# Input projection of a decoder layer: weight chunks of 2 k tiles by 512 columns instead of 4 by 256

## The diff under test

In the phases Q, KV, R and G a chunk is now 2 k tiles by 512 columns, still 512 KB, in rows of 2 KB, and eight chunks make a wide group that fills both accumulators: the left 256 columns go to accumulator 0, the right 256 to accumulator 1. TensorE multiplies the left half of chunk j, then the right half of chunk j - 1; at the end of a group the right half of the last chunk follows. The slot counts as multiplied after the right half. The left accumulator's end has a semaphore of its own. The last retention results, of which one was emitted inside the loop's last two chunks, are now emitted after the loop or in the first two chunks of the next iteration. Three semaphores of the side work are merged in one, and the side work of phase Q moves from chunks 3 to 6 to chunks 7 to 10.

```diff
+WIDE = 512
+SLOT = KT * NC
-        raw = place("raw", [P, RING, KT, NC], F32)
+        raw = place("raw", [P, RING, SLOT], F32)
...
+        def wide_group(w, col, rhs, n_tiles, ready=None):
+
+            return [Chunk(piece(w, col, k, 2, WIDE), rhs, k, 2, (0, 1), k == 0, k + 2 == n_tiles, ready and ready(k + 2), WIDE)
+                    for k in range(0, n_tiles, 2)]
...
-                for i in range(per // NC):
-                    out += group(w_in, col(start, per, i * NC), h, DT, i % 2, ready=ready)
+                for i in range(per // WIDE):
+                    out += wide_group(w_in, col(start, per, i * WIDE), h, DT, ready=ready)
...
-        phG = Phase(plan, 4, sum((group(w_in, col(g0, 512, i * NC), h, DT, n) for i in range(2) for n, g0 in enumerate((GR, GF))), []))
+        phG = Phase(plan, 4, sum((wide_group(w_in, col(g0, 512, 0), h, DT) for g0 in (GR, GF)), []))
...
+        def half_done(eng, ph, it, j, n):
+
+            if n == 0:
+                eng.wait_ge(S["first_half"], ph.wide_group(it, j) + 1)
+            else:
+                group_done(eng, ph, it, j)
...
+            def half(ph, it, j, a):
+
+                c, n, s = ph.chunks[j], ph.number(it, j), j % RING
+                xh, xl = c.rhs
+                hi, lo = ring_slot(whi, c, s), ring_slot(wlo, c, s)
+                if c.first:
+                    pe.wait_ge(free[a], ph.group(it, j, a) + 1)
+                if c.ready:
+                    pe.wait_ge(S[c.ready[0]], c.ready[1])
+                pe.wait_ge(S["hi_made"], n + 1)
+                for t in range(c.n_kt):
+                    for m in range(2):
+                        w = hi[:, t, (a * 2 + m) * P:(a * 2 + m + 1) * P]
+                        mm(acc[a][:, m, 0:T], w, xh[:, c.kt0 + t, :], start=c.first and t == 0, stop=False)
+                        mm(acc[a][:, m, 0:T], w, xl[:, c.kt0 + t, :], start=False, stop=False)
+                pe.wait_ge(S["lo_made"], n + (RING + 1))
+                for t in range(c.n_kt):
+                    for m in range(2):
+                        last = mm(acc[a][:, m, 0:T], lo[:, t, (a * 2 + m) * P:(a * 2 + m + 1) * P], xh[:, c.kt0 + t, :],
+                                  start=False, stop=c.last and t == c.n_kt - 1)
+                if a == 1:
+                    last.then_inc(S["multiplied"], 1)
+                elif c.last:
+                    last.then_inc(S["first_half"], 1)
 
             def multiply(ph, it, j):
                 c, n, s = ph.chunks[j], ph.number(it, j), j % RING
+                if c.cols == WIDE:
+                    half(ph, it, j, 0)
+                    if not c.first:
+                        half(ph, it, j - 1, 1)
+                    if c.last:
+                        half(ph, it, j, 1)
+                    return
...
-                if j == 3:
+                if j == 7:
                     forget_logits()
                     side_rows()
...
                 if phQ.chunks[j].last:
-                    group_done(act, phQ, 0, j)
-                    i0, ac = j // 4 * 2, phQ.chunks[j].acc
-                    A(qT8[:, i0:i0 + 2, :], acc2(ac), ACT.Copy, scale=QS).then_inc(free[ac], 1)
...
+                    for ac in (0, 1):
+                        half_done(act, phQ, 0, j, ac)
+                        i0 = j // 8 * 4 + ac * 2
+                        A(qT8[:, i0:i0 + 2, :], acc2(ac), ACT.Copy, scale=QS).then_inc(free[ac], 1)
...
-                        rope(phR, it, j, (rk2, rk2, rq2, rq2)[g][:, g % 2, :, :])
+                        for ac in (0, 1):
+                            rope(phR, it, j, ac, (rk2, rq2)[j // 8][:, ac, :, :])
                     sample_step(phR.number(it, j))
-                    if it and j == 1:
-                        ret_result(it - 1, 1)
...
+                    if it and j < 2:
+                        ret_result(it - 1, j)
...
-                        ret_result(it, 0)
-                    if j == 31:
-                        ret_result_lo(it, 0)
+            ret_result(1, 0)
             ret_result(1, 1)
+            ret_result_lo(1, 0)
             ret_result_lo(1, 1)
```

More of the change, by code:

```diff
@@ L106, with __init__ @@
 class Chunk:
-    def __init__(self, src, rhs, kt0, n_kt, acc, first, last, ready=None):
+    def __init__(self, src, rhs, kt0, n_kt, accs, first, last, ready=None, cols=NC):
         self.src, self.rhs, self.kt0, self.n_kt = src, rhs, kt0, n_kt
-        self.acc, self.first, self.last, self.ready = acc, first, last, ready
+        self.accs, self.acc, self.first, self.last, self.ready = accs, accs[0], first, last, ready
+        self.cols, self.size = cols, n_kt * cols
 class Phase:
@@ L121, in __init__ @@
         self.group0 = list(plan["groups"])
-        self.per = [sum(c.first for c in chunks if c.acc == a) for a in (0, 1)]
+        self.per = [sum(c.first for c in chunks if a in c.accs) for a in (0, 1)]
+        self.wide0, self.n_wide = plan["wide"], sum(c.last for c in chunks if c.cols == WIDE)
+        plan["wide"] += iters * self.n_wide
         plan["chunks"] += iters * len(chunks)
@@ L128, in number, with group, wide_group, size @@
         return it * len(self.chunks) + (self.chunk0 + j)
-    def group(self, it, j):
-        acc = self.chunks[j].acc
-        before = sum(c.first for c in self.chunks[:j + 1] if c.acc == acc) - 1
+    def group(self, it, j, acc=None):
+        acc = self.chunks[j].acc if acc is None else acc
+        before = sum(c.first for c in self.chunks[:j + 1] if acc in c.accs) - 1
         return it * self.per[acc] + (self.group0[acc] + before)
-    def n_kt(self, j):
-        return self.chunks[j % len(self.chunks)].n_kt
+    def wide_group(self, it, j):
+        return it * self.n_wide + (self.wide0 + sum(c.last for c in self.chunks[:j]))
+    def size(self, j):
+        return self.chunks[j % len(self.chunks)].size
 class Chain:
@@ L192, in after @@
             return (made[name][0] + made[name][1] + 31) // 32 * 32
-        raw = place("raw", [P, RING, KT, NC], F32)
-        whi = place("whi", [P, RING, KT, NC], F32R)
-        wlo = place("wlo", [P, RING, KT, NC], F32R)
+        raw = place("raw", [P, RING, SLOT], F32)
+        whi = place("whi", [P, RING, SLOT], F32R)
+        wlo = place("wlo", [P, RING, SLOT], F32R)
         hT_hi = place("hT_hi", [P, DT, T], F32R)
@@ L323, in layer_kernel @@
         page_in = [sem(f"page_in{i}") for i in range(PAGES)]
[L324 to L326 removed]
+        names = """hi_made lo_made multiplied first_half act_step dve_step ident_in cst_in parrows_in wff_in bf_in ptab_in p_in
+          cst_par xn_made xn_act_made xn_scale xs_var x_std xT_ps lf_made wff_hi wff_made side_ps h_made h_hi h_lo ln_std lsg_abs lsg_ln logf_made
+          p_hi p_made past_in decay_ps f_evac f_q_sb q_stored f_ktok_ps f_ktok_sb f_score_ps f_score_sb f_exp
           f_prob f_probT_ps f_probT_sb f_vtok_ps f_vtok_sb f_o_ps f_o_hi f_o_lo f_store_k f_store_v f_decay lfd_made
@@ L339, in layer_kernel, with piece @@
         W = {k: a[k] for k in ("w_in", "w_ret_proj", "w_fox_proj", "w_out", "w1", "w3", "w2", "w_pg", "w_pe")}
-        def piece(w, col, kt0, n_kt):
+        def piece(w, col, kt0, n_kt, n_cols=NC):
             def src(it):
-                return w[kt0 * P:(kt0 + n_kt) * P, ds(col(it), NC)].rearrange("(t p) n -> p t n", p=P)
+                return w[kt0 * P:(kt0 + n_kt) * P, ds(col(it), n_cols)].rearrange("(t p) n -> p t n", p=P)
             return src
@@ L351, in group, with ring_slot @@
                 n = min(KT, n_tiles - k)
-                out.append(Chunk(piece(w, col, kt_row0 + k, n), rhs, k, n, acc_i, k == 0, k + n == n_tiles,
+                out.append(Chunk(piece(w, col, kt_row0 + k, n), rhs, k, n, (acc_i,), k == 0, k + n == n_tiles,
                                  ready and ready(k + n)))
             return out
-        plan = {"chunks": 0, "groups": [0, 0]}
+        def wide_group(w, col, rhs, n_tiles, ready=None):
+            return [Chunk(piece(w, col, k, 2, WIDE), rhs, k, 2, (0, 1), k == 0, k + 2 == n_tiles, ready and ready(k + 2), WIDE)
+                    for k in range(0, n_tiles, 2)]
+        def ring_slot(tile, c, s):
+            return tile[:, s, 0:c.size].rearrange("p (t n) -> p t n", t=c.n_kt)
+        plan = {"chunks": 0, "groups": [0, 0], "wide": 0}
         RQ, RK, RV, RG, FQ, FK, FV, FF = (1024 * i for i in range(8))
@@ L413, in load @@
                 sp.sem_inc(S["sp_step"], 1)
-                sp.dma_start(raw[:, j % RING, 0:c.n_kt, :], src).then_inc(raw_in[j % RING], 16)
+                sp.dma_start(ring_slot(raw, c, j % RING), src).then_inc(raw_in[j % RING], 16)
             def stream(ph):
@@ L460, in split_hi @@
         def split_hi(act, ph, it, j):
-            n, s, k = ph.number(it, j), j % RING, ph.n_kt(j)
+            n, s, k = ph.number(it, j), j % RING, ph.size(j)
             act.wait_ge(raw_in[s], slot_uses(ph, it, j) * 16)
             act.wait_ge(S["multiplied"], n + 1)
```

(100 more changed lines are left out.)

2 lines of the change are left out of this document (1 added, 1 removed).

## The computation

```python
def branch_inputs(h, w_in, b_f, pos):
    z = h @ w_in                       # (264, 2048) @ (2048, 11272)
    rq, rk, rv, rg, fq, fk, fv, ff, gr, gf = jnp.split(z, cuts, axis=-1)
    rq = rope(...); rk = rope(...) * (DK_R ** -0.5)
    ...

def trunk_layer(h, p, pos, attend, ...):
    rq, rk, rv, fq, fk, fv, logf, gr, gf = branch_inputs(...)
    o_r, s_new, o_f = attend(...)      # retention with states, attention over 64 cached pages
    o_r = group_norm(o_r) * silu(rg)
    mix = (sigmoid(gr) * (o_r @ w_ret_proj) + sigmoid(gf) * (o_f @ w_fox_proj)) @ w_out
    x1 = layer_norm(ALPHA * h + mix)
    ffn = (silu(x1 @ w1) * (x1 @ w3)) @ w2
    ple = sigmoid(x1 @ w_pg) * (p @ w_pe)
    return layer_norm(ALPHA * x1 + ffn + ple)
```

## Where the time went without the edit

| | before |
|---|---|
| time, median of 3 | 1911.34 us |
| span of the profiled execution | 1911.3 us |
| TensorE busy | 1778.5 us (93%) |
| VectorE busy, ScalarE busy | 1021.1 us, 783.9 us |
| weight split on ScalarE (L464), one | 1038 ns |
| weight split on VectorE (L469), one | 1201 ns |
| copy of an accumulator on ScalarE (L1108, L989, L1040), one | 0.61 us |
| DMA packets of the whole kernel | 325701, of which 300544 from 512 B to under 2 KB |
| w_in chunks, issue to landing, median | 6.5 us |
| TensorE waiting for the updated state (L810 behind L1482), 515 to 684 us | 25.8 us in 4 waits |

### Profiler output for the unedited kernel

How to read it: one execution, slowest core, us unless ns; L and a number is a source line. 1 busy time by engine, 2 the same in 40 slices (tenths; PEclk the granted TensorE clock), 3 DMA queues, 4 the chain that set the end, 5 groups by cost and what they waited for, 6 DMA issues and landing times.

```text
span 1911.3 us, 38145 instructions
## 1 busy us (share of the span) xinstructions
PE 1778.5 (93%) x14262; PEld 1717.2 (90%) x14262; DVE 1021.1 (53%) x2118; ACT 783.9 (41%) x918; POOL 116.2 (6%) x196
## 2 busy tenths in 40 slices
PE   4789999999969789999979999999999999999996
PEld 3679989989868678999969999999999999999995
DVE  4236677576656645566565544444444444445454
ACT  4234343433433434443344455555433343343333
POOL 3000111111112111000000000000000000000000
PEclk9889999999988889999989999999999999999998
DMA  5265878788689999555515555555555655555551
GB/s 150 60 192 170 270 229 303 263 287 315 216 307 345 317 314 303 187 176 185 178 50 187 178 180 181 180 179 179 175 178 179 187 176 177 183 178 169 178 180 46
DMA packets 325701, 386.44 MB, mean 202 GB/s; under 512 B 23552, under 2 KB 300544, under 8 KB 325464
## 3 DMA queue, kind: packets, MB, share of 16 engines
q1 hardware_dynamic: 296336, 287.74, 48.4%
q0 software_dynamic: 26272, 95.57, 13.8%
q10 hardware_dynamic: 2992, 1.79, 0.3%
HBM read 371.21 MB, written 13.84 MB: 201 GB/s over the span
## 4 chain that ended last, share of the span: by engine, by line
PE 75%; DMA 8%; DVE 6%; issue 4%; SPq 3%; ACT 3%; POOLq 1%; ACTq 1%; POOL 0%; DVEq 0%
PE acc L535 23%; PE acc L540 23%; PE acc L536 23%; DMA stateS<-in_state_ret 3%; DMA out_ret_state_sample<-stateS 2%; SPq L426 1%; DMA page<-in_cache_v 1%; SPq L427 1%; DVE pagesum L1310 1%; DVE stateS L1482 1%; PE X L871 1%; DVE wlo L469 1%; ACT whi L464 1%; DMA raw<-in_w_in 1%; PE X L654 1%
## 5 line engine op out<-in xcount | busy, mean ns | idle before, releaser
L469 DVE TENSOR_TENSOR wlo<-raw,whi 128x1024 fp32r<-128x1024 f32 (+1 forms) x552 | 658.5, 1201 | 719.7 <-ACT whi L464 713.3
L464 ACT ACTIVATE whi<-raw 128x1024 fp32r<-128x1024 f32 (+1 forms) x552 | 568.8, 1038 | 712.6 <-PE acc L540 635.6
L535 PE MATMUL acc<-x_hi,whi 128*128 128x264 f32 x1664 | 415.5, 285 | 10.5 <-DVE x_lo L1621 6.8
L536 PE MATMUL acc<-x_lo,whi 128*128 128x264 f32 x1664 | 414.8, 285 | 0.0
L535 PE MATMUL acc<-hT_hi,whi 128*128 128x264 f32 x1408 | 374.2, 299 | 23.5 <-ACT whi L464 23.5
L536 PE MATMUL acc<-hT_lo,whi 128*128 128x264 f32 x1408 | 364.3, 292 | 0.0
L535 PEld LDWEIGHTS acc<-x_hi,whi 128*128 128x128 f32 x1664 | 313.6, 188 | 11.6 <-issue 7.2
L536 PEld LDWEIGHTS acc<-x_lo,whi 128*128 128x128 f32 x1664 | 315.0, 189 | 0.0
L535 PEld LDWEIGHTS acc<-hT_hi,whi 128*128 128x128 f32 x1408 | 276.8, 197 | 34.7 <-issue 33.0
L536 PEld LDWEIGHTS acc<-hT_lo,whi 128*128 128x128 f32 x1408 | 278.0, 197 | 0.6 <-issue 0.5
L540 PE MATMUL acc<-x_hi,wlo 128*128 128x264 f32 x1664 | 239.0, 286 | 0.0
(11 more groups left out here) (324 smaller groups left out, 1542.1 us busy)
## 6 DMA issues: line engine op xcount, KB each, us to landing
raw<-in_w SPq DMA_DIRECT2D x256, 512.0 KB, 3.7
raw<-in_w_in SPq DMA_DIRECT2D x176, 512.0 KB, 6.5
page<-in_cache_k POOLq DMA_DIRECT2D x64, 512.0 KB, 5.3
page<-in_cache_v POOLq DMA_DIRECT2D x64, 512.0 KB, 7.0
raw<-in_w_out SPq DMA_DIRECT2D x32, 512.0 KB, 4.2
raw<-in_w_pg SPq DMA_DIRECT2D x32, 512.0 KB, 3.4
stateS<-in_state_ret POOLq DMA_DIRECT2D x8, 1024.0 KB, 9.0
out_ret_state_sample<-stateS POOLq DMA_DIRECT2D x8, 1024.0 KB, 8.5
```

The lines of the kernel that those rows point to most:

```text
L464: nc.scalar.activation(whi[:, s, 0:k, :], raw[:, s, 0:k, :], ACT.Copy).then_inc(S["hi_made"], 1)
L469: nc.vector.tensor_tensor(wlo[:, s, 0:k, :], raw[:, s, 0:k, :], whi[:, s, 0:k, :].bitcast(F32), ALU.subtract).then_inc(S["lo_made"], 1)
L535: mm(acc[c.acc][:, m, 0:T], w, xh[:, c.kt0 + t, :], start=c.first and t == 0, stop=False)
L536: mm(acc[c.acc][:, m, 0:T], w, xl[:, c.kt0 + t, :], start=False, stop=False)
```

## Measured

New time over old: 1.013, so slower.

The changed kernel takes 1938.95 us (median of 4 runs, 1936.72 to 1940.11); the kernel before took 1912.16 us in the same comparison. The ratio is 1.013, with a 95% interval of 1.0102 to 1.0158: the change makes the kernel 27 us slower. The forecast was 1915 us in a range up to 1933.

What follows compares the result with a forecast made beforehand. It took TensorE to bound the kernel up to about 500 us, and the load and store of retention states from 515 to 684. Its terms, 17 - 3 - 6 - 3 = +5 us, gave about 1915 us, between 1895 and 1933.

Steps and rivals of the forecast that it cites:

- 15 us of stalls at the accumulators: At group ends, TensorE waits for accumulator copies: 0.3 us in each of 18 groups (5 us), plus 10 us in rotary groups.
- 2 us of moved work: Before the state loads: the last retention results, now all behind their loop, start those loads about 2 us later.
- 3 us that fall into other waits: Of the 17 us of added cost, some 3 fall where TensorE waits for states anyway.
- 9 us of transfer time: Weight loads with half the descriptors: 6 us saved where transfers bind and 3 us elsewhere.
- slack in the ring: Reason given for rounding the forecast down to about 1915 us; no size of its own.
- The four rotary groups: At their ends, waits for both splits and three VectorE operations take 5.3 us: a stall of 2.4 each, 10 us.
- 6 + 3 us: Saving on weight loads: 6 us in the stretch where transfers bind, 3 us elsewhere, where little waits for weights.
- 4 to 8: Saving in us on the weight queue where transfers bind, as 6 to 13% of its 62 us of each engine.
- 13%: Upper end of the share saved of the weight queue's 62 us of each engine, where transfers bind.

## Afterwards

### Why the forecast had the right sign and far too small a size

The forecast was +5 us, 1915 us: 15 us of stalls at the accumulators and 2 us of moved work, less 3 us that fall into other waits and less 9 us of transfer time. Measured were 27 us more.

**The main cause: the lag of the right half.** TensorE multiplied the right half of a chunk behind the left half of the next one, so that the signal "chunk multiplied", which frees a slot for the splits, came later. With the right half of a chunk multiplied directly behind its left half, and nothing else changed, the kernel took 1912.7 us, against 1939 with the lag and 1912 to 1915 for the kernel before (medians of three comparisons). The other way round, the kernel before, with its narrow chunks and 1 KB rows, took 1943.1 us when only that signal was given one chunk later, which is a whole chunk of matmuls late and not half a chunk, so an upper reading. The late signal alone is enough for the loss, and without it there is none.

**How it costs.** Each engine works off its own program. ScalarE's step j begins with the split for chunk j + 3, which waits for the signal of chunk j - 1; all its side work of step j stands behind that split, and VectorE's behind its own split, which waits for ScalarE's. In the kernel before the signal of chunk j - 1 came when TensorE had ended chunk j - 1. With the lag it comes at the end of TensorE's slot j (left half of j, right half of j - 1), just as TensorE turns to its own side work of step j. Between the signal and TensorE's meeting points, where it needs a result of the side work of another engine, there is one chunk, 2.9 us, less. For a state the sum is: TensorE wants it behind chunk 6 of a lap (the seven chunks from one state to the next), VectorE updates it in step 5. The start of that step was two chunks ahead (5.8 us) for 1.0 of split, 1.2 of the low part and 3.3 of update, 5.5 together, and is now one chunk ahead: 2.6 us short by this estimate. The waits for the states do not bear it out: in all they are 29.9 us with the lag, 29.4 without it and 31.7 in the kernel before, and behind them stand the loads of the states, for which ScalarE waits 32.2 us after and 44.0 before. The shift shows in the sums behind the last state. In the timeline of TensorE after, these are the last two states and the sums behind them (start, us, line, operation, idle before and its releaser):

```profile
744.58 1.05 PE L868 MATMUL X<-stateS,qZ 128*8 128x256 f32 x16 [1.15 <-DVE stateS L1538]
770.42 1.05 PE L868 MATMUL X<-stateS,qZ 128*8 128x256 f32 x16 [1.53 <-DVE stateS L1538]
779.80 0.41 PE L880 MATMUL X<-orS,cst 128*128 128x32 f32 x2 [2.66 <-DVE orS L1568]
789.24 0.63 PE L880 MATMUL X<-small,cst 128*128 128x32 f32 x4 [1.35 <-ACT small L1172]
806.05 0.36 PE L593 MATMUL acc<-orT_hi,whi 128*128 128x264 f32 x1 [0.89 <-ACT gate L1166]
```

and in the kernel before:

```profile
749.23 1.05 PE L810 MATMUL X<-stateS,qZ 128*8 128x256 f32 x16 [1.13 <-DVE stateS L1482]
764.56 0.63 PE L822 MATMUL X<-small,cst 128*128 128x32 f32 x4 [0.84 <-ACT small L1114]
```

The wait of 2.66 us for orS, the retention output of the samples, is close to one chunk. It is there in each of the four measured versions whose gate phase has the late signal, the changed kernel among them (2.7 us in all four), and in none of the four others. The wait for the last state is no such sign: 1.53 us here, 1.13 in the kernel before and 3.10 without the lag. What stands in an engine's queue waits for what stands before it. The Trainium skill says so in "PSUM — Partial Sum Buffer", section "Engine vs sequencer instructions": ScalarE, VectorE and GpSimdE take their queues strictly in order. The traces here agree: TensorE stood 7.1 us for two gate copies of 1.1 us together, queued behind ScalarE's wait of 9.8 us for a state. Timeline of ScalarE after:

```profile
707.63 2.19 ACT L1150 ACTIVATE stateS<-stateS 128x512 f32<-128x512 f32 x4 [9.81 <-DMA stateS<-in_state_ret]
709.72 1.04 ACT L482 ACTIVATE whi<-raw 128x1024 fp32r<-128x1024 f32 x1
710.67 1.09 ACT L1166 ACTIVATE gate<-acc 128x528 f32<-128x528 f32 x2
```

Nor is the state's meeting point the whole cost: with TensorE's state step one chunk later and the lag kept, its wait for the state fell from 29.9 to 7.7 us, its waits for value pages rose from 8.0 to 23.3, and the kernel still took 1936 us.

Where TensorE stood can be read from the two versions that differ in the lag alone, one profiled execution each: its waits add up to 156.0 us with the lag and 133.6 without it. Of these 22 us, 9.2 are waits for value pages (16.9 against 7.7), 4.2 for splits, 3.0 for gate copies, 2.7 for orS, and the rest is small. How far each of them goes back to late splits, and why the pages come later, stays open; every version of the signal moves all of them.

**The step of the forecast that failed.** It gave the lag no term at all, and the lag cost 26 us. It said that a split waits for the right half, used that only for the copies at the end of a group, and rounded down "for slack in the ring". That slack is there for the matmuls: from the end of phase Q to the end of the changed phases TensorE waits for no split in the kernel before and 0.3 us for one after. (That its waits for splits fell from 26.0 to 16.4 us is no gain; in phase Q the wait for the copy qT took the place of some.) The slack isn't there for the side work, which shares the queues with the splits; for the states it had been placed with about 0.3 us to spare, by the sum above.

**The right sign was luck.** The terms that the forecast did have come to nothing together: without the lag, with the wide chunks, the longer rows, the shared end of the accumulators and the moved results all in place, the kernel took 0.9992 of the time before (0.9978 to 1.0006).

**The stalls at the accumulators, forecast as 15 us.** Both accumulators now end together, so the next group was to wait for a copy at each of 22 groups. The mechanism is real, the size wrong. The four rotary groups, priced at 2.4 us each, cost 1.6 us in two waits, and the keys of one group 0.3 us: TensorE's side work at the ends of groups (two value pages from 289.46 to 291.79 us, 2.3 us with a wait of 1.1, at the end of one rotary group) fills the gap. The longest wait, 16.6 us for a copy of phase Q, costs little: it is 17.7 us in the version without the lag, which is as fast as the kernel before. What was not priced is a copy queued behind a wait for a transfer: 7.1 us at one gate group, left at 6.6 without the lag. In that version the stretch from the first state load to the last gate copy took 265.1 us against 260.9 before; I take that wait to be its reason, but no run removed it.

**The saving by longer rows, forecast as 6 + 3 us.** The packet time was forecast at 93 ns for 2 KB, and 91.6 ns for 1,927 bytes were measured, beside 49.5 ns for 994. Per byte that is 5% less, about 3 of the weight queue's 62 us in the state stage and not 4 to 8: the forecast set 93 ns for 2,048 bytes beside 99 ns for twice 994, and its 13% come from no row. The median landing of a weight chunk fell from 10.9 to 7.5 us. But this was not time on the path: with the same order and 1 KB rows the kernel took 1935.5 us with the lag and 1910.1 without it, 3.4 and 2.6 us less than with 2 KB rows, differences within the intervals. The Trainium skill gives each packet a fixed cost ("DMA: Bandwidth & Descriptors", section "Why small descriptors are slow (HBM only)"), and the packet times here agree: two packets of 994 bytes take 99 ns, one of 1,927 takes 91.6. In the stage a state is loaded only after the one before is stored, and that chain gained next to nothing: the median landing of a state load in the whole kernel went from 9.0 to 9.7 us, that of a store from 8.5 to 7.4.

**The moved retention results, forecast as 2 us.** Those of the last pass now all stand between the last silu copy (of the retention phase's last accumulator) and the first state load. That stretch is 8.0 us (519.8 to 527.8) against 5.8 (511.4 to 517.2): 2.2 us. Without the lag the first state load still came 4.5 us earlier than in the kernel before, so these 2 us do not decide; what made that version faster ahead of the gates was not tested.

### What to carry to other kernels

When engines run in lockstep by a "slot is free" signal and carry side work in the same queues, ask of every reordering how far the signal moves in steps against each engine's meeting points, and not only whether the ring stays full. Half a chunk of lag on one engine took a whole chunk from every handover of side work. Test it by moving the signal alone; that is an edit of a few lines, and here it reproduced the loss. And a long wait in a list (16.6 us here) can cost next to nothing where the supply sets the pace, while many short ones add up.

### What I had not expected of the hardware

The weight packets became cheaper by 5% per byte (91.6 ns for 1,927 bytes, 49.5 for 994) in a stage where the DMA engines were at 93%, and the stage did not get shorter. From the first state load to the last it took 225.5 us after and 216.0 before; without the lag it took 218.4 us with 2 KB rows and 214.0 with 1 KB rows (one profiled execution each). With the same bytes in one-KB pieces both versions of the order were about 3 us faster in the whole kernel, not slower, and the landing of the states in them (9.1 us for a load in the stage, against 9.9 with 2 KB rows, both with the lag) went the same way. Whether shorter weight packets really are kinder to the other queue is left open by runs whose intervals overlap.
